# Gram's rounds between the first steps of the scan's inverse, and four side slots in front of it

### What is the reference?

```python
def _wkv7_scan(r, w, k, v, a, b):            # L = 272 tokens, H = 16 heads, N = 64
    def step(S, inp):
        r_t, w_t, k_t, v_t, a_t, b_t = inp
        sa = jnp.einsum('bhvk,bhk->bhv', S, a_t)
        S = (S * w_t[:, :, None, :] + sa[..., None] * b_t[:, :, None, :]
             + v_t[..., None] * k_t[:, :, None, :])
        return S, jnp.einsum('bhvk,bhk->bhv', S, r_t)
    xs = tuple(jnp.swapaxes(t, 0, 1) for t in (r, w, k, v, a, b))
    _, y = lax.scan(step, jnp.zeros((B, H, N, N), F32), xs)
    return jnp.swapaxes(y, 0, 1)
```

```python
    z_rwkv, z_fox, z_gate = jnp.split(proj, (RWKV_COLS, RWKV_COLS + FOX_COLS), axis=-1)
    y_a = _rwkv7(z_rwkv, ...)
    y_b = _fox(z_fox, q_g, k_g, f_bias)
    g_a, g_b = jnp.split(jax.nn.sigmoid(z_gate), 2, axis=-1)
    merged = g_a * (y_a @ w_a) + g_b * (y_b @ w_b)
```

### What was edited?

On TensorE, the eight rounds of "gram" no longer stand behind "blocks" in one piece. They become four pairs, `gram(n, c)`, and take the places of the four single side slots that followed "p2", "p4", "s8" and "v16". The four slots join the two that stand ahead of "p2", so that six follow "blocks". ScalarE takes two of its side slots ahead of the copy of the blocks (six there in place of four) and leaves out those behind "p2" and "s8". VectorE takes two slots more ahead of the blocks (four in place of two) and leaves out the one behind "nm" and the one between two gram masks. Its first two gram masks move behind "s8t" and "s16t", the third behind "v64".

```diff
-        INV_DVE = [..., "nm", "nm_diag", "ip4", "gram", "s8t", "s16t",
-                   "s32t", "gm0", "v64", "x64t", "v128", "x128"]
+        INV_DVE = [..., "nm", "nm_diag", "ip4", "s8t", "s16t",
+                   "gram", "s32t", "gm0", "v64", "x64t", "v128", "x128"]
...
-        PE_INV = ["p2", "r1t", "p4", "s8", "v16", "s16", "v32", "s32", "v64", "x64t", "x64",
+        PE_INV = ["p2", "r1t", "p4", "gram0", "s8", "v16", "gram1", "s16", "v32", "s32", "v64", "x64t", "x64",
...
                 mm.then_inc(*rp.did(("blocks", j)))
-                for c in range(2):
+
+                def gram(n, c):
+
                     t0, t1 = META + c * P, META + c * P + 64
-                    for n, src in enumerate((bh, kh)):
-                        o = [psum[:, 2 * n + h, 2 * P * c:2 * P * (c + 1)].rearrange("p (a t) -> p a t", a=2)
-                             for h in range(2)]
-                        for h, r in enumerate(hs):
-                            pe.matmul(o[h][0:64], src[r, t0:t1], ar[r, :, t0:t0 + P], start=True, stop=True)
-                        for h, r in enumerate(hs):
-                            mm = pe.matmul(o[h][64:P].rearrange("p a (b t) -> p a b t", b=2), src[r, t1:t1 + 64],
-                                           ar[r, :, t1:t1 + 64].unsqueeze(2).broadcast_to([RHD, 2, 2, 64]),
-                                           start=True, stop=True)
-                mm.then_inc(*rp.did(("gram", j)))
-                side(2)
+                    src = kh if n else bh
+                    o = [psum[:, 2 * n + h, 2 * P * c:2 * P * (c + 1)].rearrange("p (a t) -> p a t", a=2)
+                         for h in range(2)]
+                    for h, r in enumerate(hs):
+                        pe.matmul(o[h][0:64], src[r, t0:t1], ar[r, :, t0:t0 + P], start=True, stop=True)
+                    for h, r in enumerate(hs):
+                        mm = pe.matmul(o[h][64:P].rearrange("p a (b t) -> p a b t", b=2), src[r, t1:t1 + 64],
+                                       ar[r, :, t1:t1 + 64].unsqueeze(2).broadcast_to([RHD, 2, 2, 64]),
+                                       start=True, stop=True)
+                    if c:
+                        mm.then_inc(*rp.did((f"gram{n}", j)))
+
+                side(6)
...
                 dve("n8t")
                 product(4, n8t, n8, "p2")
-                side(1)
+                gram(0, 0)
                 dve("ip2")
                 product(5, ip2, i8t, "r1t")
                 act("p2")
                 product(4, p2t, p2, "p4")
-                side(1)
+                gram(0, 1)
                 dve("ip4")
                 act("r1t")
                 product(4, r1t, ip4, "s8")
-                side(1)
+                gram(1, 0)
                 dve("s8t")
                 product(5, nm16, s8t, "v16")
-                side(1)
+                gram(1, 1)
                 act("v16")
                 product(4, v16, s8, "s16")
...
                 ins.then_inc(*ra.did(("toks", j)))
-                side(4)
+                side(6)
...
                 evac("p2", rd.after(("p2t", j)), p2, 4)
-                side(1)
                 evac("r1t", PEA("r1t"), r1t, 5)
                 side(1)
                 evac("s8", rd.after(("s8t", j)), s8, 4)
-                side(1)
                 evac("v16", PEA("v16"), v16, 5)
...
                 v.tensor_tensor(V_, psum[:, 0, 0:TOK], V_, ALU.mult).then_inc(*D_("bv"))
-                side(2)
+                side(4)
...
-                side(1)
                 v.wait_ge(*A_("nm"))
...
                 TT(ip4, blocks_of(4, 5), table_of("ident_blocks"), ALU.add).then_inc(*D_("ip4"))
-                v.wait_ge(*PEA("gram"))
-                gram_mask(0, 0)
-                side(1)
-                gram_mask(0, 1).then_inc(*D_("gram"))
...
                 turned("s8t", "s8", s8t)
+                v.wait_ge(*PEA("gram0"))
+                gram_mask(0, 0)
                 side(1)
-                gram_mask(1, 0)
                 turned("s16t", "s16", s16t)
+                gram_mask(0, 1).then_inc(*D_("gram"))
                 side(2)
...
                 v.tensor_copy(v64, blocks_of(0, 4)).then_inc(*D_("v64"))
+                v.wait_ge(*PEA("gram1"))
+                gram_mask(1, 0)
                 side(1)
```

More of the change, by code:

```diff
@@ L1598, in transformer_pair_kernel @@
         heads = range(2)
-        INV_DVE = ["raw1", "n8", "n8t", "i8t", "ip2", "p2t", "nm", "nm_diag", "ip4", "gram", "s8t", "s16t",
-                   "s32t", "gm0", "v64", "x64t", "v128", "x128"]
+        INV_DVE = ["raw1", "n8", "n8t", "i8t", "ip2", "p2t", "nm", "nm_diag", "ip4", "s8t", "s16t",
+                   "gram", "s32t", "gm0", "v64", "x64t", "v128", "x128"]
         INV_ACT = ["raw0", "p2", "r1t", "s8", "v16", "s16", "v32", "s32", "x64", "v128", "x128"]
@@ L1620, in transformer_pair_kernel @@
         for j in range(8):
-            rw_pe_steps += [(n, j) for n in ["sums", "bonus", "toks", "blocks", "gram"] + PE_INV
+            rw_pe_steps += [(n, j) for n in ["sums", "bonus", "toks", "blocks"] + PE_INV
                             + ["x0", "u0", "s0", "x1", "u1", "y1s1", "x2", "u2", "y2"]]
```

### What did one profiled run look like?

The page is one execution under the profiler, slowest core; times in us unless marked ns, Lnnn a source line. Parts: engine busy times, 40 slices in busy tenths (PEclk is TensorE's granted clock), DMA queues, the critical chain, the costliest instruction groups (busy, mean ns, idle before and its releaser), DMA issues.

```text
span 2900.6 us, 55153 instructions
## 1 busy us (share of the span) xinstructions
PE 2862.3 (99%) x23517; PEld 2636.6 (91%) x23517; DVE 1734.1 (60%) x2522; ACT 1223.4 (42%) x1788; POOL 53.0 (2%) x102
## 2 busy tenths in 40 slices
PE   9999999999999999999999999999999999999999
PEld 8999998888888999899888888889998888889999
DVE  6467757655666444854655665766666566655444
ACT  5355544333333433644433333455443333333333
POOL 1000000000000000000000000000000000000000
PEclk9999999999999999999999999999999999999999
DMA  7666445565555555455433335445555555555553
GB/s 244 199 168 169 155 160 174 180 194 184 186 182 189 188 185 182 147 174 160 117 102 103 102 89 160 121 128 175 189 188 177 186 188 188 183 190 181 184 188 131
DMA packets 370328, 485.21 MB, mean 167 GB/s; under 512 B 12359, under 2 KB 181654, under 8 KB 370150
## 3 DMA queue, kind: packets, MB, share of 16 engines
q1 hardware_dynamic: 362752, 471.55, 51.2%
q0 software_dynamic: 4112, 7.88, 0.9%
q10 hardware_dynamic: 3302, 3.39, 0.4%
HBM read 475.76 MB, written 7.01 MB: 166 GB/s over the span
## 4 chain that ended last, share of the span: by engine, by line
PE 91%; DVE 6%; issue 1%; ACT 1%; DMA 1%; DVEq 0%; SPq 0%; ACTq 0%
PE psum L338 20%; PE psum L344 12%; PE psum L343 12%; PE psum L342 12%; PE psum L340 10%; PE psum L543 6%; PE psum L547 5%; PE psum L545 5%; DVE w_lo L328 2%; PE psum L1792 1%; DVE arena L716 1%; PE psum L1780 0%; DVE arena L704 0%; PE psum L2611 0%; DVE act L791 0%
## 5 line engine op out<-in xcount | busy, mean ns | idle before, releaser
L328 DVE TENSOR_TENSOR w_lo<-w_raw,w_hi 128x1024 fp32r<-128x1024 f32 x728 | 859.2, 1222 | 797.6 <-ACT w_hi L319 797.6
L319 ACT ACTIVATE w_hi<-w_raw 128x1024 fp32r<-128x1024 f32 x728 | 731.4, 1052 | 1162.1 <-PE psum L340 591.7
L338 PE MATMUL psum<-act,w_hi 128*128 128x512 f32 x2816 | 989.8, 394 | 8.8 <-issue 4.5
L342 PE MATMUL psum<-act,w_hi 128*128 128x256 f32 (+2 forms) x3024 | 854.8, 283 | 7.0 <-issue 4.5
L344 PE MATMUL psum<-act,w_lo 128*128 128x256 f32 (+2 forms) x3024 | 855.7, 283 | 0.0
L343 PE MATMUL psum<-act,w_hi 128*128 128x256 f32 (+2 forms) x3024 | 855.7, 283 | 0.0
L340 PE MATMUL psum<-act,w_lo 128*128 128x256 f32 x2816 | 790.7, 281 | 0.0
L338 PEld LDWEIGHTS psum<-act,w_hi 128*128 128x128 f32 x2816 | 529.7, 188 | 136.8 <-DVE w_lo L328 11.2
L342 PEld LDWEIGHTS psum<-act,w_hi 128*128 128x128 f32 (+1 forms) x3024 | 571.7, 189 | 11.4 <-issue 8.3
L344 PEld LDWEIGHTS psum<-act,w_lo 128*128 128x128 f32 (+1 forms) x3024 | 572.4, 189 | 0.0
L343 PEld LDWEIGHTS psum<-act,w_hi 128*128 128x128 f32 (+1 forms) x3024 | 568.6, 188 | 0.1
(11 more groups left out here) (391 smaller groups left out, 1578.5 us busy)
## 6 DMA issues: line engine op xcount, KB each, us to landing
w_raw<-w_in SPq DMA_DIRECT2D x128, 1024.0 KB, 5.7
w_raw<-w_down SPq DMA_DIRECT2D x88, 1024.0 KB, 5.0
w_raw<-w_gate_up SPq DMA_DIRECT2D x88, 1024.0 KB, 5.0
w_raw<-w_gate SPq DMA_DIRECT2D x44, 1024.0 KB, 5.2
w_raw<-w_up SPq DMA_DIRECT2D x44, 1024.0 KB, 5.2
w_raw<-w_out SPq DMA_DIRECT2D x16, 1024.0 KB, 5.0
w_raw<-w_o SPq DMA_DIRECT2D x16, 1024.0 KB, 5.0
w_raw<-w_branch_a SPq DMA_DIRECT2D x8, 1024.0 KB, 5.0
```

Of the source, the lines that this page charges most:

```text
L319: nc.scalar.activation(w_hi[:, s % 2, 2 * h:2 * h + 2, 0:wd], w_raw[:, s % RAW, 2 * h:2 * h + 2, 0:wd], ACT.Copy).then_inc(hi_ready, 1)
L328: nc.vector.tensor_tensor(w_lo[:, s % 2, 2 * h:2 * h + 2, 0:wd], w_raw[:, s % RAW, 2 * h:2 * h + 2, 0:wd], w_hi[:, s % 2, 2 * h:2 * h + 2, ...
L338: pe.matmul(dst.rearrange("p (h n) -> p h n", h=2), w1, both_parts, start=first, stop=False, skip_group_check=True)
L342: pe.matmul(dst, w1, act_hi[:, k, tok], start=first, stop=False, skip_group_check=True)
```

### What were the times without the change?

| | before |
|---|---|
| time, median of 3 runs | 2901.3 us (2900.22 to 2906.09) |
| the profiled execution: its own time, its span | 2902.62 us, 2900.6 us |
| TensorE (PE) busy | 2862.3 us (99%) |
| VectorE (DVE) busy | 1734.1 us (60%) |
| ScalarE (ACT) busy | 1223.4 us (42%) |
| granted TensorE clock | 0.996 of full speed |
| chain that ended last, by engine | PE 91%, DVE 6%, issue 1%, ACT 1%, DMA 1% |
| window 1400 to 1760 us (the scan): PE, DVE, ACT busy | 351.70, 217.78, 135.03 us |

### What happened to the run time?

The edit hardly moved the run time (-0.30%).

The changed kernel took 2893.99 us (median of 20 runs, 2891.42 to 2901.37); the kernel before took 2902.39 us in 20 runs. The ratio is 0.9970 with a 95% interval of 0.9963 to 0.9977: 8.4 us less, with 6.7 to 10.7 us in the interval. The prediction was 2893.5 us.

What follows compares the result with a forecast made beforehand. TensorE, paced by its own program order, was taken to bound the scan. Wait removed 4.5 us, plus regrouping 4.8 us, minus less cover 1.6 us, gave 7.7 us less: 2893.5 us, range 2887 to 2903 us.

Steps and rivals of the forecast that it cites:

- the way to 2909 us: Scan's four gaps between dependent products: each short by half a microsecond, 16 us in eight steps; chance of slower 0.08.

### Why the predicted time held, and which steps of it did not

**The main cause** of the 8.4 us, for some 3 to 4 us of them, is a wait that the change takes away, ahead of "p2", the first of the chain of small products. Before, TensorE waited there 4.5 us over four of the eight steps of the scan for a turned block from VectorE, which waited for ScalarE's copy of the diagonal blocks. The trace of the changed kernel has no such wait, and the gain from the blocks to "s16", the sixth product, 5.3 us in the traces, lies in the steps that had it. When ScalarE's copy alone was made late in the changed kernel, with TensorE's new order kept, TensorE waited 6.0 us there over all eight steps and the kernel took 2900.0 us, 0.9995 of the kernel before on the same chip, where the changed kernel is at 0.9970. Among runs at a granted clock of 0.997 or more, the kernel before took 2899.0, the changed one 2893.3 and the one with the late copy 2898.8 us: 5.5 us for 6.0 us of waiting. At that rate the 4.5 us are 4.1 of the 5.7 us between the first two (an estimate). Taking the wait alone from the kernel before gave 2.6 to 3.6 us at a like clock, from few runs, and 1.5 us in the median of all. What is left of the 5.7 us, 1.6 to 3.1 us, is put down to the new order and to pauses described below; no run separates these two.

**The second part, about 2 us, is a steadier clock**, which the prediction did not have. In the kernel before TensorE stopped for 1.3 to 1.8 us in the middle of "s32", a later product, of the fifth step, with all operands ready, and in the second of its two traces the granted clock then stood at 1.2 GHz for 13.6 us. In the changed kernel the pauses in the scan were 0.9 us or less. The median moved by 7.5 us over all runs with a clock on record and by 5.7 us among those at 0.997 or more, which leaves 1.8 us. The lower clock goes with the long pause and not with the wait: of the kernel before and of the one with ScalarE's copy taken earlier, which both have that pause, 20 of 64 runs were at 0.995 or less; of the three kernels without it (the changed one, the same with the late copy, and the early copy with TensorE's stream moved), 2 of 47, and none of the 11 runs with the late copy. The kernel with empty gaps between its products is left out here, since its clock fell behind these gaps.

Step by step:

- *A microsecond that TensorE saves or waits in the scan is a microsecond of the kernel.* Held in part: 6.0 us of waiting put back cost 5.5 us, 4.5 us taken away alone gave 2.6 to 3.6 us, both at a like clock.
- *The 4.5 us of waiting would go: the turned block would be ready about 4.5 us after the blocks, and TensorE would need it at 4.7 us, behind six side slots.* Held: 4.33 and 4.73 us after the first slot began.
- *Fewer groups of side slots, and the score matrices ("Gram") in four pieces, would give a net 0.6 us a step, 4.8 us in all.* This step failed: the term was too large. Six slots in a row took 4.73 us as reckoned, 0.77 us less than two and four single ones (1.70 + 4 x 0.95). But the four pieces of Gram cost 0.59 us each, 2.4 us, where 2.1 was estimated and 1.89 had been spent. The net is 0.3 us a step, 2.4 us in all. After the wait ahead of "p4" the new order takes 9.88 us in an undisturbed step where the old one, with the turned block in time, takes 10.0 to 10.2: 0.1 to 0.3 us gained.
- *"p4", the third product, would wait 0.2 us a step, and the three gaps behind it would be about even.* Held: from "r1t", the product before it, to "p4" went from 0.33 to 0.49 us, 1.3 us in all. The other gaps took 1.04 us in every undisturbed step, so the half microsecond too short in each of the four, the way to 2909 us, did not come. With Gram in front of the slots and nothing between the products they took 0.92 to 0.98 us in most steps, so two rounds of Gram just fill the time that the copies need.
- *What was missing from the sum:* pauses in TensorE's own stream. With the products closer together they came in "v16", the product ahead of "s16", of three odd steps and cost 0.5 to 1.1 us each, 2.4 us together, where the kernel before lost 1.0 us up to "s16" of its first step. They took back most of what the regrouping had won in the odd steps. Three more, of 0.4 to 0.7 us, stood behind "s16" in even steps.

So the total was met with one term too large by some 2 us and another, the clock and its pauses, left out. That these two nearly cancel, and the time came out within 0.5 us of the forecast, is luck. The order of Gram was not needed for the time: the kernel before with ScalarE's copy taken earlier, and with 32 idle products that move TensorE's later instructions by 128, took 2891.8 us, 0.9966 of the kernel before on its chip. The early copy without them was at 0.9994: its trace was 4.8 us shorter up to "s16", but the pause in the fifth step was still there (1.43 us), and 5 of its 11 runs were at 0.995 or less. How much the move by 128 would give with the wait left in place was not measured.

What causes the pause is shown by its place. In the scan one of the profile's instruction queues moves a packet of 16 KB for every 256 instructions that the trace has of TensorE (46 packets for 11778 in the first trace of the kernel before). Seven of the eight traces have pauses in the scan of over 0.25 us without a visible cause, 23 together. Counted from the start of the trace, the first matmul behind each of them has a number of TensorE instructions ahead of it that is 7 or 8 past a multiple of 256: in the fifth step 26631 = 104 x 256 + 7, in both traces of the kernel before. And each ended 2.2 to 2.8 us after a packet of that queue had begun. So I read the pause as TensorE waiting for its next block of instructions. The Trainium skill, "Runtime: NRT & Kernel Launch", section "Instruction fetch mechanics", says that an engine's instructions are fetched in blocks of 256, 16 KiB, and that crossing a block is mostly hidden. The traces here agree with the size, 256 a packet, and show where it is not hidden: 0.3 to 1.8 us were seen. Why the pause in the fifth step is followed by the lower clock in some executions and not in others stays open.

### What carries over to other kernels?

When one engine is busy for 99% of the span, look for the few waits that it has, and ask on which *place* of another engine's program they hang: here ScalarE's copy stood behind a piece of side work that could only start after a later TensorE slot, and one side slot fewer ahead of the copy took the wait out of the trace. Fill the gaps of a dependent chain with whatever just covers the copies, but do not leave them empty: with the gaps left empty the kernel lost 11 us in the chain itself and some 15 us more, in runs whose mean clock was 0.988 to 0.992. If a change takes time out of the trace and the runs don't show it, compare the granted clocks of the runs before the theory is given up.

### What did the runs show of the hardware?

- In dense rows of small products TensorE can stop with all operands ready. Thirty-six matmul records of 32 x 32 pass in 0.45 us, and in a row of thirty-two TensorE stopped for up to 1.80 us after nineteen of them. All 23 such pauses in the scan stand at the same place of a block of 256 TensorE instructions. Moving the stream by 128 instructions took the kernel with the early copy from 0.9994 to 0.9966 of the kernel before.
- The granted clock fell to 1.2 GHz behind a stretch of 4.40 us in which TensorE was busy for 2.64 us, and behind pauses of 1.8 us (in the scan) and 1.6 to 2.0 us (behind it); it stayed at 2.4 GHz behind 4.86 busy us of 5.40 and, in some executions, behind the same pauses, which then lasted 1.3 to 2.3 us.
